# A unit's residual gate row made ahead of its last sums, with products in the normed rows' buffer

## The edit

The gate row of a unit becomes a step of its own (`grow`), which stands up to three steps of sums ahead of the unit's end, and behind the last step there that is neither a sum nor a choice of experts. ScalarE copies the row whole, 1024 wide, into `xn`, a buffer of the normed rows that stands free then. At the end of the unit VectorE multiplies both halves of `acc` by it into `xn`, which frees `acc`, and adds the first half to `x`. The second half is added in a step of its own (`res`), behind the first two dots of the next unit; a new semaphore `gr` keeps ScalarE's later writes of that buffer behind it. The buffer `gate` goes.

```diff
@@ -42,6 +42,7 @@
 CV = 2
 KEPT = 16
 KEPT_BESIDE = 14
+AHEAD = 3
 WG = 16
 NG = P // WG
 WCH = 2
@@ -239,6 +240,14 @@
         + woven(levels[last + 4:], [(("latT", 1), 9)])
     return [("hp", 0)] + spread(opening + heads[H:], projections(1, 0, 0, LATE)) + [("fgate", 1, 0, 1)] \
         + spread(rows[ahead:NCU - KEPT], trunk) + spread(rows[NCU - KEPT:], keys_values(1)[:KEPT_BESIDE])
+
+
+def with_gate_row(u, steps):
+
+    last = max(i for i, step in enumerate(steps) if step[0] != "v" or i < len(steps) - AHEAD)
+    while steps[last][0] in ("v", "topk", "soft", "y") and last >= len(steps) - AHEAD:
+        last -= 1
+    return steps[:last + 1] + [("grow", u)] + steps[last + 1:]
 
 
 def plan():
@@ -282,11 +291,13 @@
         if u == 0:
             out += first_unit()
         else:
-            out += [("hp", u)] + spread(rest, beside_u.get(u, []))
+            steps = spread(rest, beside_u.get(u, []))
+            steps.remove(("u", u, 0))
+            out += [("hp", u), ("u", u, 0), ("res", u - 1)] + steps
         out.append(("gelu", u))
-        out += spread([(("v", u, c), 1) for c in range(NCV)], beside_v[u])
+        out += with_gate_row(u, spread([(("v", u, c), 1) for c in range(NCV)], beside_v[u]))
         out.append(("fin", u))
-    return out + [("y", NU - 1)]
+    return out + [("res", NU - 1), ("y", NU - 1)]
 
 
 PLAN = plan()
@@ -384,8 +395,12 @@
         return {"dot": 1, "gl": 1, "wv": 1, "tp": 1, "te": 1, "wz": 2}
     if name == "v":
         return {"gv": CV, "wz": int(a[1] in PLACED)}
+    if name == "grow":
+        return {"it": 1, "ra": 1}
     if name == "fin":
-        return {"it": 1, "ra": 1, "rb": 1, "xh": 1, "ia": 1, "xr": 1}
+        return {"xh": 1, "xr": 1}
+    if name == "res":
+        return {"gr": 1}
     if name == "y":
         return {"ms": 1, "rt": 1, "y": 1}
     return {}
...
@@ -887,7 +901,7 @@
             open_pair = None
             open_tile = None
             items, banks = [], []
-            freed = {"ia": 0, "id": 0, "te": 0, "td": 0}
+            freed = {"ia": 0, "id": 0, "te": 0, "td": 0, "ra": 0}
 
             def wtile():
                 nonlocal wn
@@ -925,8 +939,8 @@
 
                 pe.wait_ge(C["te"], freed["te"])
 
-            def gate_row(which, g, l):
-                b = pair("ia")
+            def gate_row(which, g, l, by="ia"):
+                b = pair(by)
                 last = (3 * which + 3) * SECT - 1
                 pe.wait_ge(C["id"], after(("ada", l, last) if l else ("ada4", l, last // GA), "id"))
                 for c in range(KC):
@@ -1229,9 +1243,9 @@
                 pe.wait_ge(C["wv"], u + 1)
                 transposes([gl[:, :]])
 
-            def finish(k, u):
+            def residual_gate(k, u):
                 p = max(q for q in range(4) if U0[q] <= u)
-                gate_row(1, *PASSES[p])
+                gate_row(1, *PASSES[p], "ra")
 
             pe.wait_ge(s_const, CONST + 16)
             pe.wait_ge(s_cond, 1)
@@ -1239,7 +1253,7 @@
             do = {"norm": norm, "inp": project, "inc": project_late, "hg": recurrence, "hgo": from_state, "latT": latents_T, "kpe": rope_keys_T,
                   "kn": keys_T, "va": values, "q": queries, "sc": scores, "pt": turned, "pv": head, "outp": output, "wq": peer_queries,
                   "score": sub_key_scores, "ada": modulation, "ada4": modulation_four, "soft": soft, "gelu": gelu, "v": sum_v,
-                  "fin": finish}
+                  "grow": residual_gate}
             for k, step in enumerate(PLAN):
                 if step[0] in do:
                     do[step[0]](k, *step[1:])
@@ -1257,6 +1271,10 @@
 
             def copy(dst, src, **kw):
                 return nc.scalar.activation(dst, src, ACT.Copy, **kw)
+
+            def gate_used(k):
+                if before(k, "gr"):
+                    act.wait_ge(C["gr"], before(k, "gr"))
 
             def root(k, dst, src):
                 act.wait_ge(C["ms"], before(k, "ms") + 1)
@@ -1372,6 +1390,7 @@
                         start_tile(k, p, t + 1)
                     n = before(k, "tp")
                     for d in range(2):
+                        gate_used(k)
                         copy(KTn[:, d], got_t(n + d)).then_inc(C["te"], 1)
                     src = got_pair(before(k, "it"))
                     copy(o[:, t, :], src[:, 0:512])
@@ -1529,13 +1550,11 @@
                 if c in PLACED:
                     place(u, PLACED[c])
 
-            def finish(k, u):
+            def residual_gate(k, u):
                 b = got_pair(before(k, "it"))
-                if u:
-                    act.wait_ge(C["xr"], u)
-                copy(gate[:, :], b[:, 0:512]).then_inc(C["ra"], 1)
-                act.wait_ge(C["rb"], u + 1)
-                copy(gate[:, :], b[:, 512:1024]).then_inc(C["ia"], 1)
+                for name in ("tp", "id", "cn", "hg"):
+                    act.wait_ge(C[name], before(k, name))
+                copy(xn[:, :], b).then_inc(C["ra"], 1)
 
             def result(k, u):
                 root(k, sty[:, 2:3], sty[:, 1:2])
@@ -1549,7 +1568,7 @@
                   "latn": latents, "latT": latents_T,
                   "kpe": rope_keys_T, "kn": keys_T, "va": values, "q": queries, "sc": scores, "pt": turned, "outp": output,
                   "wq": peer_queries, "score": sub_key_scores, "soft": soft, "hp": normed_rows, "gelu": gelu, "v": sum_v,
-                  "fin": finish, "y": result}
+                  "grow": residual_gate, "y": result}
             for k, step in enumerate(PLAN):
                 if step[0] in do:
                     do[step[0]](k, *step[1:])
@@ -1893,18 +1912,22 @@
             def finish(k, u):
                 p = max(q for q in range(4) if U0[q] <= u)
                 xt = x[:, PASSES[p][0] + u - U0[p], :]
+                dve.wait_ge(C["ra"], u + 1)
                 dve.wait_ge(C["gv"], H * TOPK * (u + 1))
-                dve.wait_ge(C["ra"], u + 1)
-                v.tensor_tensor(acc[:, 0:512], acc[:, 0:512], gate[:, :], ALU.mult).then_inc(C["rb"], 1)
-                dve.wait_ge(C["rb"], u + 1)
-                v.tensor_tensor(xt[:, 0:512], xt[:, 0:512], acc[:, 0:512], ALU.add).then_inc(C["xh"], 1)
-                dve.wait_ge(C["ia"], before(k, "ia") + 1)
-                link(v.tensor_tensor(acc[:, 512:1024], acc[:, 512:1024], gate[:, :], ALU.mult))
+                v.tensor_tensor(xn[:, 0:512], acc[:, 0:512], xn[:, 0:512], ALU.mult).then_inc(C["xh"], 1)
+                v.tensor_tensor(xn[:, 512:1024], acc[:, 512:1024], xn[:, 512:1024], ALU.mult).then_inc(C["xr"], 1)
+                dve.wait_ge(C["xh"], u + 1)
+                v.tensor_tensor(xt[:, 0:512], xt[:, 0:512], xn[:, 0:512], ALU.add)
+
+            def residual(k, u):
+                p = max(q for q in range(4) if U0[q] <= u)
+                xt = x[:, PASSES[p][0] + u - U0[p], :]
+                dve.wait_ge(C["xr"], u + 1)
                 for lo, at in ((0, 64), (64, 0)):
                     to = xt[lo:lo + 64, 512:1024]
-                    ins = v.tensor_tensor(to, to, acc[at:at + 64, 512:1024], ALU.add)
-                ins.then_inc(C["xr"], 1)
-                dve.wait_ge(C["xr"], u + 1)
+                    ins = v.tensor_tensor(to, to, xn[at:at + 64, 512:1024], ALU.add)
+                ins.then_inc(C["gr"], 1)
+                dve.wait_ge(C["gr"], u + 1)
 
             def result(k, u):
                 i = u - (NU - 5)
@@ -1965,7 +1988,7 @@
             link(v.tensor_scalar(omlb[:, :, :, :], lb[:, :, :, :], -1.0, 1.0, ALU.mult, ALU.add))
             do = {"rms": normed, "fgate": forget, "hg": recurrence, "hm": first_merge, "hgS": states, "hgo": from_state, "hgfin": out_norm, "latn": latents,
                   "q": queries, "sc": scores, "pv": head, "outp": output, "topk": topk, "soft": soft, "gsum": gate_sums, "u": dots, "gelu": gelu,
-                  "fin": finish, "y": result, "ada": modulation, "ada4": modulation_four, "adafin": modulation_end}
+                  "fin": finish, "res": residual, "y": result, "ada": modulation, "ada4": modulation_four, "adafin": modulation_end}
             for k, step in enumerate(PLAN):
                 if step[0] in do:
                     do[step[0]](k, *step[1:])
```

More of the change, by code:

```diff
@@ L514, in build @@
         x = sb("x", [P, 5, D])
-        gate = sb("gate", [P, D // 2])
         hT = sb("hT", [P, KC, DEC])
@@ L677, in build @@
             "ra",
-            "rb",
+            "gr",
             "xh",
```

## The computation

```python
def peer(h, w_q, sub_keys, u, v):          # for one block of 128 tokens
    ...                                    # idx, best_s: top 16 of 256 candidates for each of 8 heads
    gate = jax.nn.softmax(best_s, axis=-1)
    ue = u[idx]
    act = jax.nn.gelu(jnp.einsum('td,thkd->thk', xb, ue).astype(jnp.float32), approximate=False)
    ve = v[idx]
    return jnp.einsum('thk,thkd->td', (gate * act).astype(xb.dtype), ve)

# in trunk_layer, behind the attention and the recurrence:
    h2 = rmsnorm(x, P['norm_ffn'][l]) * (1 + scale2) + shift2
    x = x + gate2 * peer(h2, P['peer_wq'][l], P['peer_keys'][l], P['peer_u'][l], P['peer_v'][l])
```

## Where the time went without the edit

| | before |
|---|---|
| measured, median of 3 runs | 4294.89 us |
| lowest and highest | 4283.8 and 4295.96 us |
| profiled execution, own time | 4285.73 us |
| profiled execution, span | 4283.9 us |
| TensorE (matmul) busy | 62% |
| VectorE busy | 62% |
| GpSimd busy | 57% |
| ScalarE busy | 16% |
| DMA, mean over the span | 370 GB/s |

### One profiled run, no edit

The page is one execution under the profiler, slowest core; times in us unless marked ns, Lnnn a source line. Parts: engine busy times, 40 slices in busy tenths (PEclk is TensorE's granted clock), DMA queues, the critical chain, the costliest instruction groups (busy, mean ns, idle before and its releaser), DMA issues. The chain is left out here.

```text
span 4283.9 us, 53816 instructions
## 1 busy us (share of the span) xinstructions
PE 2668.0 (62%) x20166; PEld 1679.2 (39%) x20166; DVE 2646.9 (62%) x6585; ACT 681.6 (16%) x1516; POOL 2437.7 (57%) x2565
## 2 busy tenths in 40 slices
PE   7798767665777875066785665866576485045045
PEld 6657635353346642042372353435423451010000
DVE  3188762785457734976774487279647907981930
ACT  3314321111111102010102222201011100000000
POOL 0023354565654556756657755556576656777775
PEclk8899789667876897578788876976786686566567
DMA  7576699999999999999999998999999999999998
GB/s 290 217 262 214 206 346 370 341 396 400 419 375 382 372 419 355 407 389 419 373 417 387 379 410 327 385 357 390 397 414 387 399 386 381 419 419 405 419 420 361
DMA packets 456818, 1586.35 MB, mean 370 GB/s; under 512 B 71152, under 2 KB 73456, under 8 KB 455280
## 3 DMA queue, kind: packets, MB, share of 16 engines
q0 software_dynamic: 368640, 1342.34, 79.5%
q1 hardware_dynamic: 87920, 240.56, 14.8%
HBM read 1579.27 MB, written 3.44 MB: 369 GB/s over the span
## 5 line engine op out<-in xcount | busy, mean ns | idle before, releaser
L873 POOL DMA_INDIRECT ring<-in_peer_u,eidx x1280 | 1211.5, 947 | 1126.2 <-DVE dot L1883 646.5
L873 POOL DMA_INDIRECT ring<-in_peer_v,eidxT x1280 | 1225.8, 958 | 696.9 <-PE acc L1218 371.2
L1883 DVE CUSTOM_DVE_ANT_0 ring<-ring,acc 128x1024 f32<-128x1024 f32 x1280 | 1505.7, 1217 | 149.4 <-DMA ring<-in_peer_u,eidx 118.7
L1218 PE MATMUL acc<-ring,wz 128*32 128x512 f32 x5120 | 850.5, 753 | 439.2 <-DMA ring<-in_peer_v,eidxT 427.8
L1218 PEld LDWEIGHTS acc<-ring,wz 128*32 128x32 f32 x5120 | 132.4, 120 | 926.8 <-issue 887.1
L1150 PE MATMUL pp<-hT,wring 128*128 128x128 f32 x2304 | 300.8, 294 | 47.8 <-DMA wring<-in_w_q 46.4
L1150 PEld LDWEIGHTS pp<-hT,wring 128*128 128x128 f32 x2304 | 288.7, 208 | 89.5 <-DMA wring<-in_w_q 54.8
L921 PE MATMUL tb<-ident,gl 128*128 128x128 f32 x10 | 4.7, 474 | 457.4 <-DVE gl L1890 457.4
L1825 DVE MAX8 v<-lat 128x8 f32<-128x128 f32 x160 | 38.8, 284 | 316.0 <-ACT lat L1259 305.2
L957 PE MATMUL pp<-hT,wring 128*128 128x128 f32 (+2 forms) x768 | 203.1, 428 | 14.3 <-DMA wring<-in_w_in 10.0
L921 PEld LDWEIGHTS tb<-ident,gl 128*128 128x128 f32 x10 | 1.8, 181 | 459.8 <-DVE gl L1890 459.8
(11 more groups left out here) (279 smaller groups left out, 3621.6 us busy)
## 6 DMA issues: line engine op xcount, KB each, us to landing
wring<-in_w_q SPq DMA_DIRECT2D x123, 512.0 KB
wring<-in_w_in SPq DMA_DIRECT2D x110, 512.0 KB
wring<-in_w_ada SPq DMA_DIRECT2D x66, 512.0 KB
wring<-in_w_out SPq DMA_DIRECT2D x59, 512.0 KB
ring<-in_peer_u,eidx POOLq DMA_INDIRECT x1280
ring<-in_peer_v,eidxT POOLq DMA_INDIRECT x1280
ring<-in_w_ada SPq DMA_DIRECT2D x30, 512.0 KB, 6.7
ring<-in_w_in SPq DMA_DIRECT2D x15, 512.0 KB, 9.2
```

What stands on the lines that cost most here:

```text
L873: pool.indirect_dma_start(ring[:, G_SLOT[n], :], None, A[table], bass.IndirectOffsetOnAxis(ap=rows, axis=0),).then_inc(s_g[G_SLOT[n]], 16)
L1218: ins = nc.tensor.matmul(acc[32 * q:32 * q + 32, half * 512:(half + 1) * 512], wz[:, at:at + 32], row[:, half * 512:(half + 1) * 512], sta ...
L1883: v.tensor_tensor_reduce(rows, rows, acc[:, :], 1.0, 0.0, ALU.mult, ALU.add, dot[:, n:n + 1])\
```

## A guess before measuring

The prediction took the gather stream to bound the kernel at seams: 36 us from nine seams plus about 3 us at the end, discounted to about 30 us, gave 4264 us, range 4248 to 4283.

## Timing with the edit

The kernel now needs 0.63% less time.

The changed kernel takes 4261.32 us (median of 7 runs, 4259.17 to 4273.4) against 4290.88 us for the kernel before, timed beside it (median of 7, 4283.8 to 4297.71). The ratio is 0.9937, 95% interval 0.9922 to 0.9952: faster by 27 us, give or take 6.5. (The ratio stands on all runs; the two medians lie 29.56 us apart.) The profiled execution spans 4259.5 us, against 4283.9 us.

A forecast was written before the change was run, and what follows sets the result against it.

The forecast's parts named there:

- The late second add: At each seam: putting the last add (1.39 us) behind two dots takes it off the chain, giving back about 0.5 us.
- The chain, 4.8 us shorter: From last sums to first dot: two products and one add remain, some 2.2 us; first dot about 4.8 us earlier.
- About 4 us at each of nine seams: At seams between units: GpSimd's stall of 4.4 us beyond its cadence almost vanishes; nine seams give 36 us.
- two seams where attention ends late: There the gate row still stands just before the last sums, 3.58 us on a slow clock; only some 2.5 us saved.
- The row delays the last sums at every seam: Gate row delays last sums 2 to 3.6 us, late add holds attention back; time near 4290 us; slower 0.03.
- The end of the kernel, about 3 us: At the kernel's end, which has the same chain as the seams, the change saves about 3 us.
- The discount from 39 to 30 us: Over the whole kernel: two late-attention seams save less and other TensorE and VectorE waits take back part; about 30 us remain.

The follow-up runs named there:

- idle second row: Changed kernel plus a second gate row made by TensorE behind each unit's last sums, which no product or copy waits for; 4279.43 us, ratio 0.9955.

## Review

### Why the prediction was right, and where it missed

The forecast was 4264 us, faster; the kernel took 4261.32 us, a ratio of 0.9937 to the kernel before.

**The main cause.** The stream of gathers, which bounds this part of the kernel, stood still at every seam between two units for what the seam was longer than the ten row buffers cover, and the change shortened the seam. At the last seam the time from the last sum to the first dot went from 6.96 to 2.12 us, GpSimd's stall of 4.72 us behind it went, and the DMA engines, which had fallen to 167 GB/s behind the seam, kept 371 GB/s. With 2.87 us of filler work put on VectorE in this chain, and nothing else altered, the seam was 5.02 us long, and the ratio went back from 0.9937 to 0.9984. With the gate row put back at the unit's end instead, the seam was 5.03 us long and the ratio 0.9993 (the two intervals overlap). So the length of this chain is the cause, and not what fills it.

**Which part of the change carries it.** The gate row, moved off the end of the unit. With the row alone put back there the ratio was 0.9993 (0.9979 to 1.0007): the products in the normed rows' buffer and the late second add gain nothing by themselves that can be measured. With the row ahead, and products and adds put back as they were, the ratio was 0.9948. With the second add alone put back ahead of the dots it was 0.9945. Both intervals overlap that of the whole change, so whether these two parts add 0.1% or nothing stays open.

**The late second add.** The prediction took this add, 1.39 us, off the chain for about 0.5 us given back. This step failed. GpSimd issues a gather only when its buffer has been read, by one of the last sums ahead of the seam or by a dot of the new unit behind it. Over the first 32 gathers of nine units its waits on dots came to 45.5 us with the add put back ahead of the dots and to 46.0 us with it behind two of them, and the times cannot be told apart. At the last seam it waits 0.72 us either way, once for the first dot and once two gathers later. At six seams the wait at that later gather grew by 0.4 to 2.0 us over the kernel before, 6.2 us in all.

**What the buffers cover.** At the last seam before the change the stall was 4.42 us beyond GpSimd's usual gap of 0.30, for a seam of 6.96 us, so the buffers covered the first 2.5 us. Over eight of the nine seams it is 1.3 to 3.8 us. At the seam ahead of unit 8, GpSimd has no stall at all with a seam of 4.37 us (products in place), 3.48 us (second add ahead) or 2.11 us (whole change): below what the buffers cover, a shorter seam bought nothing.

**The chain, 4.8 us shorter.** Right at the last seam: 6.96 - 2.12 = 4.84 us. The row, its copy and the alternation of VectorE with ScalarE went, as predicted. Seven of the nine seams are now 2.11 to 2.15 us long. The other two, behind the first unit of each layer, went from 16.6 and 16.2 to 10.2 and 11.3 us: there VectorE is still choosing experts when the last sum ends. The prediction counted all nine as one kind.

**About 4 us at each of nine seams.** GpSimd's waits on dots over the first 32 gathers of nine units fell from 92.9 to 46.0 us, 5.2 us a seam. Its waits on sums in the same stretch rose from 12.9 to 26.7 us. So 33.1 us remain, 3.7 us a seam, and they are uneven: ahead of unit 5 the waits rose, from 7.0 to 8.1 us. The prediction put the loss at two seams where attention ends late, as a chain only 2.5 us shorter. At the one of them that it showed, behind unit 1, the chain became as short as elsewhere (8.49 to 2.13 us). The loss came in another form, as a wait ahead of the seam, and elsewhere too: 7.78 us between units 2 and 3, where there had been none.

**The row delays the last sums at every seam.** This was the strongest way to the other side, and it happened in part: the waits ahead grew mostly at four of nine seams. What it costs depends on TensorE's clock. At two of these seams, between units 2 and 3 and between units 4 and 5, the profiles of eight kernels show both clocks, with the row just before the last sum and without it there. GpSimd's wait for the last sums, in us (its usual gap of 0.30 counts as none):

| | full clock | half clock |
|---|---|---|
| row ahead of the last sum, units 2 and 3 | 2.34 | 6.32 to 7.86 |
| row ahead of the last sum, units 4 and 5 | 1.90 to 2.67 | 7.79 to 7.84 |
| no row there, units 2 and 3 | none | 3.79 |
| no row there, units 4 and 5 | none | 5.05 |

So at these seams the row costs about 2 us of waiting at the full clock and 2.5 to 4 us at half of it, and half the clock costs 3.5 to 4.8 us without any row. These are single executions, and the half-clock cells without the row are those of a kernel that leaves the row out altogether and gathers other rows. Why the clock differed was not settled. Left out altogether, the row made no faster kernel (ratio 0.9945).

Not all of the wait between units 2 and 3 is lost. In the four kernels where GpSimd waits longest there (6.32 to 7.86 us), no wait stands at the 31st gather behind the seam. In the other four one of 4.88 to 11.17 us does (6.06 us before): VectorE waits there for attention scores, behind a copy by ScalarE that waits for a store of the state to land. Over the 32 gathers of unit 3, dots and sums together, the waits went from 11.2 to 9.1 us. Whether the stall is what lets the store land earlier is not shown.

**The end of the kernel, about 3 us.** Right: from the last gather's issue to the end it takes 19.9 us (4239.57 to 4259.5) instead of 23.4 us (4260.49 to 4283.9), 3.5 us less.

**The sum.** 33.1 us less of waits at seams and 3.5 us at the end make 36.6 us; the profiled span is 24.4 us shorter. Most of the rest went between the seams, where GpSimd waits longer for sums: these waits ahead of the `v` gathers of units 1 to 9, each less the usual 0.30 us, are 234.0 us against 225.1. What lengthened them stays open. The discount from 39 to 30 us came out about right, but for reasons that the prediction had only in part; that the size fits is partly luck.

**How GpSimd's rows are to be read.** A gather shows as 0.94 us of GpSimd, and that is not when its data lands. In the chain of waits of the changed kernel the last gather is issued at 4239.57, and its sum is released 8.92 us later:

```profile
4239.57 8.92 DMA ring<-in_peer_v,eidxT
```

The Trainium skill, Perfetto Trace Analysis, section "DMA Instruction — SWDGE (GPSIMD)", says that the end the profiler reports for such a transfer is that of making its descriptors, while the data is still moving. The trace agrees, with 0.94 against 8.92 us. A stall of GpSimd is therefore felt late: at the last seam before, the stall ended at 3951.03, and the 167 GB/s stood in the 3 us behind that.

### What to carry to other kernels

Where a stream of transfers runs ahead through a ring of buffers, measure how much of a seam the ring covers (the seam, less the stall of the issuer), and take work off the chain down to that; below it a shorter seam bought nothing here. Work that is only put a few steps later on the same engine is not removed: the stall moved by two gathers with it. Look first for work on the chain that depends on nothing in it, as a row made from constants of the layer: here moving one such row, and copying it whole, made most of the gain of three edits. Then look at the other side of the seam for the bill, since the stall can come back as a wait for the engine that now does the work earlier.

### What the runs showed of the hardware

The granted clock of TensorE in the same stretch of the same work was 1.00 in one kernel and 0.50 in another (between units 2 and 3: 1.00 before, 0.50 in the changed kernel, 0.50 in the kernel without the row, and 1.00 again in the changed kernel with an idle second row), and the same row of 16 matmuls took 2.05 or 3.61 us by it. With gains of a few microseconds a seam, this moves single seams by as much as the change itself: at the seam between units 2 and 3 the changed kernel waits 7.78 us ahead of the seam, where before it waited 5.69 us just behind it, although its chain is 4.8 us shorter. Only the sum over nine seams, and timed runs, tell kernels like these apart.
